# The order of TensorE's work between two expert points in the branches of a hybrid decoder step

### What is the reference?

```python
def _layer(x, is_prompt, st, p, rel_bias):
    z = _rmsnorm(x, p['norm1_g']) @ p['w_in']            # split into aq, ak, av, pin, cq, ck, cv, ...
    ya = attention(q, k, v)                               # sliding window of 128, sinks
    yb = _pool_mixer(pin, ...)                            # trailing means of 2/4/8/16 rows, minus the row
    h, C, n, m = _mlstm(qc, kc, vc, ig, lf, ...)          # chunks of 128 rows
    x = x + merged(ya, yb, yc) @ p['w_out']
    x = x + _peer(_rmsnorm(x, p['norm2_g']), ...)

def _mlstm_chunk(carry, inp):
    D = jnp.where(causal, b[..., :, None] - b[..., None, :] + ig[..., None, :], -jnp.inf)
    m_t = jnp.maximum(b + m[..., None], jnp.max(D, axis=-1))
    S = jnp.einsum('nhld,nhsd->nhls', q, k) * jnp.exp(D - m_t[..., None])

def block(xb):                                            # in _peer: 128 experts for each token
    act = gelu(jnp.einsum('td,thkd->thk', xb, u[experts]))
    return jnp.einsum('thk,thkd->td', gates * act, v[experts])
```

### What does the change do?

On TensorE the row product and the mLSTM's scores move ahead of point 0, and the pooling's band products move behind it, between point 0 and point 1. On ScalarE the eviction of the pooled products moves behind point 0. VectorE's order stays.

```diff
--- before.py
+++ after.py
@@ -1027,6 +1027,15 @@
                         last = tr(ps[:, 5, j * P:(j + 1) * P], kcs[:, j * P:(j + 1) * P], ident)
                     last.then_inc(s["ck_tr"], 1)
 
+                    pe.wait_ge(s["diag_ready"], here)
+                    mm(ps[:, 6, :], ones[:, :], tmpi[:, 0:512], start=True, stop=True).then_inc(s["arow_mm"], 1)
+                    pe.wait_ge(s["qcT_ready"], here)
+                    pe.wait_ge(s["kcT_ready"], here)
+                    for h in range(CH):
+                        last = mm(ps[:, 4, h * P:(h + 1) * P], qcT[:, h * P:(h + 1) * P], kcT[:, h * P:(h + 1) * P],
+                                  start=True, stop=True)
+                    last.then_inc(s["S_mm"], 1)
+                    point(p, "b", t, 0)
                     pe.wait_ge(s["v_shift"], p + 1)
                     for c in range(4):
                         cols_ = slice(c * P, (c + 1) * P)
@@ -1039,16 +1048,6 @@
                             mm(ps[:, 7, cols_], own, band[:, c, :], start=True, stop=False, skip_group_check=True)
                             last = mm(ps[:, 7, c * P:c * P + 16], rows_, prev_band[64:P, c, :], start=False, stop=True, skip_group_check=True)
                     last.then_inc(s["pool_mm"], 1)
-                    point(p, "b", t, 0)
-
-                    pe.wait_ge(s["diag_ready"], here)
-                    mm(ps[:, 6, :], ones[:, :], tmpi[:, 0:512], start=True, stop=True).then_inc(s["arow_mm"], 1)
-                    pe.wait_ge(s["qcT_ready"], here)
-                    pe.wait_ge(s["kcT_ready"], here)
-                    for h in range(CH):
-                        last = mm(ps[:, 4, h * P:(h + 1) * P], qcT[:, h * P:(h + 1) * P], kcT[:, h * P:(h + 1) * P],
-                                  start=True, stop=True)
-                    last.then_inc(s["S_mm"], 1)
                     point(p, "b", t, 1)
 
                     pe.wait_ge(s["qT_ready"], here)
```

### What does the profiler show before the change?

The page is one execution under the profiler, slowest core; times in us unless marked ns, Lnnn a source line. Parts: engine busy times, 40 slices in busy tenths (PEclk is TensorE's granted clock), DMA queues, the critical chain, the costliest instruction groups (busy, mean ns, idle before and its releaser), DMA issues.

```text
span 3481.3 us, 31357 instructions
## 1 busy us (share of the span) xinstructions
PE 3039.8 (87%) x9822; PEld 1756.1 (50%) x9822; DVE 2342.6 (67%) x5336; ACT 1073.2 (31%) x3251; POOL 1203.8 (35%) x1041
## 2 busy tenths in 40 slices
PE   8998989889969889889978989988998797777777
PEld 4787545446656544446655634443665463322222
DVE  1423888865576688875676879886667688854444
ACT  1211433442212424442213423443221333332222
POOL 0000433333343334343443433442334334444433
PEclk9999999999999999999998999997999899999999
DMA  6244999999999899999999999998999999999998
GB/s 232 82 155 164 412 410 416 374 366 416 420 412 402 324 421 421 392 365 407 420 419 399 405 381 399 401 385 289 404 420 419 390 378 416 412 422 421 421 421 351
DMA packets 202214, 1302.74 MB, mean 374 GB/s; under 512 B 23200, under 2 KB 27368, under 8 KB 69783
## 3 DMA queue, kind: packets, MB, share of 16 engines
q0 software_dynamic: 148704, 1083.47, 76.5%
q1 hardware_dynamic: 49431, 205.73, 15.2%
q10 hardware_dynamic: 3912, 11.54, 0.8%
HBM read 1286.43 MB, written 15.51 MB: 374 GB/s over the span
## 4 chain that ended last, share of the span: by engine, by line
PE 54%; DMA 26%; DVE 11%; ACT 4%; issue 3%; POOL 1%; DVEq 0%; ACTq 0%; SPq 0%; POOLq 0%
PE ps L938 23%; DMA arena<-uv,eidx 22%; PE ps L981 10%; PE ps L1194 5%; PE ps L1156 5%; DVE arena L1601 4%; PE ps L1160 3%; PE ps L1177 2%; DMA wbuf<-w_merge 2%; DMA wbuf<-w_o 1%; DVE xx L1556 1%; ACT wgt L1281 1%; PE ps L999 1%; ACT dgs L1288 1%; POOL arena L2099 1%
## 5 line engine op out<-in xcount | busy, mean ns | idle before, releaser
L2099 POOL DMA_INDIRECT arena<-uv,eidx x1032 | 1201.6, 1164 | 2147.2 <-PE ps L938 1598.3
L938 PE MATMUL ps<-arena,dgs 128*128 128x512 f32 x3196 | 1533.0, 622 | 276.8 <-ACT dgs L1288 263.9
L1601 DVE CUSTOM_DVE_ANT_0 arena<-arena,xx 128x1024 f32<-128x1024 f32 x1024 | 1239.8, 1222 | 610.1 <-DMA arena<-uv,eidx 598.4
L938 PEld LDWEIGHTS ps<-arena,dgs 128*128 128x128 f32 x3196 | 610.1, 197 | 1024.1 <-issue 610.3
L1269 ACT ACTIVATE gel<-dots 128x2 f32<-128x2 f32 x516 | 104.3, 202 | 1420.7 <-DVE dots L1601 1420.1
L981 PE MATMUL ps<-wbuf,xT 128*128 128x420 f32 (+1 forms) x992 | 370.1, 520 | 10.4 <-DMA wbuf<-w_z 9.6
L1556 DVE SCALAR_TENSOR_TENSOR xx<-arena,wgt,xx 128x1024 f32<-128x1024 f32 x225 | 288.3, 1281 | 60.1 <-ACT wgt L1281 57.5
L1288 ACT ACTIVATE dgs<-cst,wgt 128x128 f32<-128x128 f32 x799 | 286.9, 396 | 16.0
L1156 PE MATMUL ps<-xT,wbuf 128*128 128x256 f32 (+1 forms) x1216 | 281.2, 385 | 8.1 <-DMA wbuf<-w_merge 6.6
L981 PEld LDWEIGHTS ps<-wbuf,xT 128*128 128x128 f32 (+1 forms) x992 | 174.0, 178 | 206.0 <-issue 194.2
L1156 PEld LDWEIGHTS ps<-xT,wbuf 128*128 128x128 f32 x1216 | 230.3, 191 | 70.0 <-DMA wbuf<-w_merge 22.2
(11 more groups left out here) (378 smaller groups left out, 2198.6 us busy)
## 6 DMA issues: line engine op xcount, KB each, us to landing
wbuf<-w_merge SPq DMA_DIRECT2D x76, 768.0 KB, 8.5
wbuf<-w_z SPq DMA_DIRECT2D x54, 840.0 KB, 8.8
wbuf<-w_q SPq DMA_DIRECT2D x64, 512.0 KB, 7.8
arena<-uv,eidx POOLq DMA_INDIRECT x1032, 12.6
wbuf<-w_o SPq DMA_DIRECT2D x26, 512.0 KB, 8.0
arena<-w_z SPq DMA_DIRECT2D x10, 840.0 KB, 5.3
arena<-w_merge SPq DMA_DIRECT2D x8, 768.0 KB, 4.7
xin<-x_prompt SPq DMA_DIRECT2D x5, 1024.0 KB, 10.0
```

Of the source, the lines that this page charges most:

```text
L938: done = mm(ps[:, half, :], dgs[:, j, :], ring[:, j, row_], start=(q == 0), stop=(q == P - 1), skip_group_check=True)
L1601: v.tensor_tensor_reduce(ring[:, j, 0:D], ring[:, j, 0:D], x, 1.0, 0.0, ALU.mult, ALU.add, dots[:, j:j + 1]).then_inc(s["dotted"], 1)
L2099: g.indirect_dma_start(ring[:, j, :], None, uv, bass.IndirectOffsetOnAxis(ap=experts, axis=0)).then_inc(got[j], 16)
```

### How long did it take before?

| what | value |
|---|---|
| median of three runs | 3485.25 us |
| the profiled execution's own time | 3483.16 us |
| its span | 3481.3 us |
| TensorE matmul busy | 3039.8 us (87%) |
| VectorE busy | 2342.6 us (67%) |
| ScalarE busy | 1073.2 us (31%) |
| GpSimd busy | 1203.8 us (35%) |
| granted TensorE clock, mean | 0.961 |
| bytes moved | 1302.74 MB, 374 GB/s |
| the chain that ended last | PE 54%, DMA 26%, DVE 11%, ACT 4% |

### Faster or slower?

The edit cost 0.62% of the run time.

The changed kernel takes 3512.11 us, median of four runs (3508.26 to 3513.18). Against the kernel before the ratio is 1.0062, with a 95% interval of 1.0045 to 1.0078: slower by 21.6 us (0.0062 of 3485.25 us), or by 26.9 us by the medians. The profiled execution took 3508.26 us.

A forecast was written before the change was run, and what follows sets the result against it. The prediction took TensorE's idle time before the row product as the cost: 22 us over six tiles with experts, half given back by estimate, nothing for the first pass. So 11 us stay: 3496 us, between 3482 and 3511 us in 8 cases of 10.

The forecast's parts named there:

- TensorE stands idle until the diagonal is ready: At the row product in the branches with experts: 4.3 and 3.0 us, mean 3.6 us, 22 us over six tiles.
- The same work follows later: The bands (about 2.9 us) and adds that filled TensorE's 4.3 us before the row product come after it instead.
- The adds come later, and with them the freeing of the ring: TensorE's adds of the point before, and the ring slots they free, come later; no size given.
- TensorE comes last at the broadcast and passes its delay on there: Behind point 1 VectorE waits for TensorE's broadcast, 14.7 us in eight tiles; a later TensorE passes its delay on.
- ScalarE makes the weights of point 0 without waiting for the pooled products: A credit at VectorE's add, which waited 2.7 us for such a weight before.
- Half of the 22 us is given back: An estimate over the six tiles with experts: half of TensorE's added idle time returns, 11 us stay.
- VectorE's sooner row product: A credit: VectorE gets the row product sooner, having waited 9.9 us for it in five tiles.
- Nothing for the first pass: No added time was counted for the first pass.
- The strongest other way: VectorE's dots set the tiles' pace, the 9.9 us largely come back, TensorE's idle time costs nothing: about 3476 us.

### Why the prediction had the right sign and half the size

The forecast was 3496 us, 11 us slower, between 3482 and 3511 us, with a chance of 0.5 for slower by over 0.3%. Measured were 3512.11 us, by the ratio of 1.0062 some 21.6 us over the kernel before. By the ratio that is 3506.9 us, inside the range; the median of the runs lies just above it. The way the time moved, and the wait that moved it, were foreseen; the size was half of what came.

The main cause of the loss: the change puts the row product, whose operand (the diagonal) VectorE makes only behind its dots of point 0, ahead of the adds and the band products, which need nothing from VectorE at that moment. TensorE then stood idle there for 17.9 us in the six tiles with experts (both tiles of passes 2 to 4), against 1.6 us before. The adds behind it freed the slots of the ring later, the bands behind it held up ScalarE, and VectorE's idle time in those tiles rose from 47.1 to 72.4 us, by 25.3 us; the tiles grew by 24.7 us, the span by 25.2 us. With the adds alone put ahead of that product again the ratio was 1.0000 (0.9990 to 1.0010), and with the operand made ahead of the dots, TensorE's order left as changed, 0.9995 (0.9986 to 1.0005).

Point by point:

- *TensorE stands idle until the diagonal is ready, 4.3 us in one tile and 3.0 us in the next, 22 us in six.* Right in kind; measured were 5.45 us and 3.01 us there, and 17.9 us in the six tiles: one had none that counts, one 1.2 us. In the first of the two, the transposes ahead of the wait had ended late in the kernel before, at a granted clock of 0.50; after the change they ran at 1.00 and ended 1.1 us sooner in the tile.
- *The same work follows later.* It did, but it took longer. TensorE was busy 324.9 us in the six tiles against 314.6 us, at a mean granted clock of 0.92 against 0.94; in the third pass's first tile the clock was 0.50 (1.2 GHz) behind the idle stand and the row product took 2.07 us against 1.02 us. The prediction had no term for this. How much of the loss it carries stays open: with the operand made ahead of the dots the clock was 0.93 and nothing was lost, and with only the adds left late it was 0.90 and the kernel 0.24% slower.
- *The adds come later, and with them the freeing of the ring.* Right, and the prediction gave it no price. In the third pass's first tile the next gather waited 13.98 us for a slot against 8.09 us, and VectorE's waits for gathered rows rose from 14.0 to 24.0 us in the six tiles. With the band products put back ahead of the row product and only the adds left late, that wait was 30.5 us and the kernel still 0.24% slower than before (0.12% to 0.37%).
- *TensorE comes last at the broadcast and passes its delay on there.* Too narrow. That wait rose only from 13.4 to 19.3 us in the six tiles; VectorE's waits for gathered rows (10.0 us more) and for the weights of point 1 (12.2 us more) grew by more. The three are not additive parts of a cause: with the wait for weights taken away, by moving ScalarE's eviction of the pooled products behind point 1, the broadcast's rose to 35.8 us and the kernel stayed 0.51% slower.
- *ScalarE makes the weights of point 0 without waiting for the pooled products.* So it did, but the eviction then stood ahead of the weights of point 1, and the products that it evicts came late: ScalarE's idle time at it rose from 13.2 to 54.7 us in the six tiles. The prediction saw only the half that helps. In the kernel before, with ScalarE's part of the change alone, the ratio was 0.9993 (0.9981 to 1.0005), no gain that can be told from none.
- *Half of the 22 us is given back.* This is the step that failed. Nothing was given back: the six tiles grew by 24.7 us, more than TensorE's added idle time of 16.3 us, and the time outside the branches was 1.1 us less. The prediction took VectorE's sooner row product as a credit; the wait for it did go (6.0 us in those tiles), but no gain is left of it: VectorE's idle time in all rose by 25.3 us.
- *Nothing for the first pass.* 1.6 us more in its two tiles.
- *The strongest other way, that VectorE's dots set the pace and TensorE's idle time costs nothing.* The second half did not hold: TensorE's longer idle time came with tiles that were 24.7 us longer. The first half is not settled: VectorE's busy time there hardly changed (329.5 us and 328.9 us), and among its added waits are 10.0 us for gathered rows, which GpSimd can fetch only into slots that the adds have freed.

On TensorE's order the Trainium skill, "TensorE: Matmul & The Clock Gate", section "The mechanism", states that matmuls start and end strictly in program order. The trace agrees: in the third pass's first tile the adds whose weights were ready at 1423.75 us started at 1434.0 us, behind the row product and the scores. The Trainium skill's "Perfetto Trace Analysis", section "Optimization Strategy", advises to find what the engine waits for at its gaps and to make that start sooner; making the diagonal ahead of the dots did that here, and the ratio went from 1.0062 to 0.9995.

### What carries over to other kernels?

On an engine that works in order, the place of a product is judged by when its operand is ready: ahead of a wait belongs the work that needs nothing from the engine waited for, above all the work that frees buffers. When work moves behind a wait, follow every buffer that it frees and every engine that stands in order behind its result before crediting anything back. And take a wait away alone before calling it the cause: of the three waits of VectorE that grew here, the one that grew most (by 12.2 us) moved the ratio only from 1.0062 to 1.0051 when it was taken away.

### What did the runs show that was not expected?

Removing 15.6 us of VectorE's waiting (for weights) changed the ratio from 1.0062 to 1.0051, inside both intervals, while 16.5 us turned up at the broadcast. TensorE's idle stands came with a lower granted clock: 0.90 to 0.92 in the six tiles of the kernels that were slower, 0.93 to 0.94 in the others. And late bands, harmless with the adds in front (ratio 1.0000), went with a further loss when the adds were late too: 1.0024 with the adds late alone, 1.0062 with both, with intervals that do not overlap.
